# One tile of a delta-rule walk moved into the steps of an expert stage

## The edit

`block_rwkv` walks tiles 0 to 2 only (`HT = 3`, `NL = 1`). Its sync queue writes tile 3's prepared operands (eleven blocks of 128x512) and, when it exists, the state after tile 2 to DRAM. The expert stage reads them back, and the list of late steps begins with tile 3's walk, two head groups of 21 steps each, then its state, output and normalization steps. In this copy of the walk `grow` adds the old value by a product with the identity in PSUM, and ScalarE makes the copy that VectorE's add made. The steps of the output projection and the memory attention follow; the half of w_out's products that needs all of tile 3 waits for it. Row products are now issued three per two steps where there was one a step; the 64 products of w_mq, two a step before, are three a step. A step's slot can hold several entries; TensorE runs one slot before and one after a batch's expert products, where both came before.

```diff
+HT = 3
+NL = NT - HT
...
-        for t in range(NT):
+        for t in range(HT):
...
+            for t in range(HT, NT):
+                spill = dram[f"tile_spill{t - HT}"]
+                kept = [v[:, :, P * t:P * (t + 1)] for v in (m.r, m.kk, m.aa, m.k, m.bon, m.gg)]
...
+            sp.dma_start(dram["state_spill"], m.state[:, 2 * HT, :, :].rearrange("p f k -> p (f k)")).then_inc(S["tile_out"], 16)
+            sp.wait_ge(S["tile_out"], 16 * (11 * NL + 1))
...
+    def products(at, name, first, last, per):
+        while first < last:
+            upto = min(first + (per if isinstance(per, int) else per[at % 2]), last)
+            put(at, name, (first, upto))
+            first = upto
+            at += 1
+        return at
...
+    c = 4
+    for j in range(NL):
+        for q in range(2):
+            put(c, "scores", (j, q))
+            put(c + 1, "masks", (j, q))
+            put(c + 3, "turn", (j, q))
+            put(c + 4, "w1", (j, q))
+            for level in range(1, LEVELS):
+                put(c + 1 + 3 * level, "join", (j, q, level))
+                put(c + 2 + 3 * level, "grow", (j, q, level))
+            put(c + 18, "solve", (j, q))
+            put(c + 19, "apply", (j, q))
+            c += 21
+        a = c - 2
+        for at, name, arg in ((3, "state", (j, 0)), (5, "state", (j, 1)), (7, "out", j), (9, "lnsq", j), (10, "lnvar", j),
+                              (12, "lnroot", j), (13, "lnscale", j), (15, "lnturn", (j, 0)), (16, "lnturn", (j, 1)),
+                              (16, "lnout", j), (19, "reload", j)):
+            put(a + at, name, arg)
...
+    at = products(a + 11, "wo", 0, 8, 1)
+    put(a + 21, "addwo", 0)
+    at = products(max(at, a + 19), "wo", 8, 16, (2, 1))
...
+    at = products(at + 5, "mq", 0, 64, 3)
...
+    at += 21
+    for i in range(4):
+        at = products(at, "mo", 8 * i, 8 * i + 8, (2, 1))
...
+                    for x, level in joins.get(BATCHES * n + b, ()):
+                        pool.wait_ge(S["r_xt0"], x + 1)
+                        if level > 2:
+                            pool.wait_ge(S["r_y_ps"], 5 * x + level - 2)
+                        pool.tensor_tensor(late.bl[level % 2], late.g[:, :, AB, :], spread(m.lvl[level], 1, 4),
+                                           ALU.mult).then_inc(S["r_bl"], 1)
...
+                elif name == "grow":
+                    j, q, level = i
+                    x = 2 * j + q
+                    low = level < LEVELS - 1
...
+                    for e in range(4):
+                        u, v = (late.xt, late.y) if low else (late.y, late.xt)
+                        pe.matmul(ps[:, bank, P * e:P * (e + 1)], m.ident, old[:, e, :], start=True, stop=False)
+                        last = pe.matmul(ps[:, bank, P * e:P * (e + 1)], u[:, e, :], v[:, e, :], start=False, stop=True)
+                    last.then_inc(S["r_x_ps" if low else "r_xt_ps"], 1)
...
-                    for i in (2 * s, 2 * s + 1):
-                        if i < len(steps):
-                            step(*steps[i])
+                    for name, arg in steps[2 * s] if 2 * s < len(steps) else ():
+                        step(name, arg)
                     experts(n, b)
+                    for name, arg in steps[2 * s + 1] if 2 * s + 1 < len(steps) else ():
+                        step(name, arg)
```

More of the change, by code:

```diff
@@ L266, in __init__, with late_w1_alpha @@
         assert c + 3072 <= COLS
+        late.r_kk = [at(1792, 2, RW), at(b[12], 2, RW)]
+        late.r = [at(1792, NF, P), at(b[12], NF, P)]
+        late.aa, late.k, late.bon, late.gg = (at(2816 + RW * i, NF, P) for i in range(4))
+        late.mt, late.dd = at(4864, NF, 2, HD), at(5376, NF, 2, HD)
+        late.r_kk_aak, late.bon_gg, late.tok = at(2816, 2 * RW), at(3840, 2 * RW), at(b[3], 4 * RW)
+        late.vt, late.at_, late.bt, late.kt = (at(b[3] + RW * i, RW) for i in range(4))
+        late.g = at(f2, 4, 4, P)
+        late.bl = [at(f2 + 2048 + 512 * i, 4, P) for i in range(2)]
+        late.x, late.xt, late.y = (at(f2 + 3072 + 512 * i, 4, P) for i in range(3))
+        late.w1 = at(f2 + 4608, 4, HD)
+        assert f2 + 4864 == base
+        late.state = at(c, 2 * NL + 1, NF, HD)
+        late.oi = at(c + 1280, RW)
+        late.ob, late.sq = at(c + 1792, HEADS, HD), at(c + 2304, HEADS, HD)
+        def late_w1_alpha(q, i):
+            lo, hi = f2 + 4608 + HD * i, b[3] + RW + HD * (4 * q + i)
+            return arena[:, lo:2 * hi - lo].rearrange("p (a x) -> p a x", a=2)[:, :, 0:HD]
+        late.w1_alpha = late_w1_alpha
 class Late:
@@ L1458, in late_steps @@
 def late_steps():
[L1460 to L1471, removed]
+    steps = [[] for _ in range(2 * BATCHES * TURNOVER)]
@@ new lines, in normed @@
+    def normed(at, r, out):
+        put(at + 1, "square", 2 * r)
+        put(at + 2, "square", 2 * r + 1)
+        put(at + 3, "var", r)
+        put(at + 5, "root", r)
+        put(at + 6, out, 0)
+        put(at + 7, out, 1)
+        return at + 8
+    at = products(a + 11, "wo", 0, 8, 1)
+    put(a + 21, "addwo", 0)
+    at = products(max(at, a + 19), "wo", 8, 16, (2, 1))
+    put(at, "addwo", 1)
+    at = products(at + 1, "wo", 16, 24, (2, 1))
+    put(at, "addwo", 2)
+    at = products(at, "wo", 24, 32, (2, 1))
@@ new lines, in late_steps @@
+    put(at - 1, "addwo", 3)
+    at = normed(at, 0, "xn")
+    for g in range(4):
+        put(at + g, "mT", g)
+    at = products(at + 5, "mq", 0, 64, 3)
+    for h, keys, exps, probs, turn, vals in ((0, 0, 3, 4, 6, 7), (1, 2, 5, 6, 8, 9), (2, 9, 12, 13, 15, 16),
+                                             (3, 11, 14, 15, 17, 18)):
+        put(at + keys, "keys", 2 * h)
+        put(at + keys + 1, "keys", 2 * h + 1)
+        put(at + exps, "exps", h)
+        put(at + probs, "probs", h)
+        put(at + turn, "pturn", h)
+        put(at + vals, "vals", 2 * h)
+        put(at + vals + 1, "vals", 2 * h + 1)
@@ new lines, in late_steps, with late_joins @@
+    at += 21
+    for i in range(4):
+        at = products(at, "mo", 8 * i, 8 * i + 8, (2, 1))
+        put(at - (i == 3), "addmo", i)
+    at = normed(at, 1, "htok")
+    for g in range(4):
+        put(at + g, "tT", g)
+    return steps[:at + 4]
+def late_joins(steps):
+    joins = {}
+    for i, slot in enumerate(steps):
+        for name, arg in slot:
+            if name == "join" and arg[2] > 1:
+                j, q, level = arg
+                joins.setdefault(i // 2 + 2, []).append((2 * j + q, level))
+    return joins
@@ L1554, in turned_tile, with rows, cols, of_chunk @@
         return dst[:, 4 * (g % 2):4 * (g % 2) + 4, P * (g // 2):P * (g // 2 + 1)]
+    def rows(h):
+        return slice(HD * (h % 2), HD * (h % 2 + 1))
+    def cols(h):
+        return slice(HD * h, HD * (h + 1))
+    def of_chunk(c):
+        return slice(CH * c, CH * (c + 1))
+    def heads(q):
+        return range(4 * q, 4 * q + 4)
+    def four(bank):
+        return ps[:, bank, :].rearrange("p (a b) -> p a b", a=4)
+    RB, AB, RK, AK = range(4)
+    B0, B1, B2 = LATE_BANK, LATE_BANK + 1, LATE_BANK + 2
     with nc.Block() as block:
@@ L1567, in late_slab, with tile_part @@
                     else:
-                        sp.wait_ge(S["m_mo_ps"], 2 * (k - 8) + 2)
+                        sp.wait_ge(S["m_mo_ps"], (k - 8) // 2 * 4 + 3 + k % 2)
                 src = dram[("w_out", "w_mq", "w_mo")[n // 4]]
                 sp.dma_start(late.slab[n % 2], src[:, 2048 * (n % 4):2048 * (n % 4 + 1)]).then_inc(S[f"m_slab{n % 2}"], 16)
+            def tile_part(j, sem, dst, first, last):
+                sp.dma_start(dst, dram[f"tile_spill{j}"][:, RW * first:RW * last]).then_inc(S[sem], 16)
             def load(name, i):
-                if name == "wo" and i in (8, 16, 24):
-                    late_slab(i // 8 + 1)
+                if name == "masks" and i == (0, 1) and NL > 1:
+                    sp.wait_ge(S["r_score_ps"], 2)
+                    tile_part(1, "r_ak_in", tile_ak, 2, 4)
+                elif name == "state" and i == (0, 0) and NL > 1:
+                    sp.wait_ge(S["r_m_ps"], 4)
+                    tile_part(1, "r_tok_in", tile_tok, 7, 11)
+                elif name == "out" and i == 0 and NL > 1:
+                    sp.wait_ge(S["r_state"], 2)
+                    tile_part(1, "r_mt_in", tile_mt, 6, 7)
+                elif name == "out" and i == NL - 1:
+                    sp.wait_ge(S["r_m_ps"], 4 * NL)
+                    late_slab(0)
+                    late_slab(1)
+                elif name == "reload":
+                    sp.wait_ge(S["r_yT"], i + 1)
+                    if i < NL - 1:
+                        tile_part(1, "r_bg_in", tile_bg, 4, 6)
+                    else:
+                        sp.dma_start(late.x1, dram["x"][TA:T, :].rearrange("(t p) d -> p t d", p=P)).then_inc(S["m_x_in"], 16)
+                        sp.dma_start(both(late.km), dram["km_spill"]).then_inc(S["m_km_in"], 16)
```

(55 more changed lines are left out.)

349 lines of the change are left out of this document (316 added, 33 removed).

## The program it belongs to

```python
def step(state, inp):                                  # group A, one token, 8 heads of 64x64
    r_t, w_t, k_t, v_t, kk_t, a_t = inp
    sa = jnp.einsum('bhvk,bhk->bhv', state, -kk_t)
    state = (state * w_t[:, :, None, :] + sa[..., None] * (kk_t * a_t)[:, :, None, :]
             + v_t[..., None] * k_t[:, :, None, :])
    return state, jnp.einsum('bhvk,bhk->bhv', state, r_t)
...
x = x + jnp.concatenate([ya, yb], axis=-1) @ w_out[l]
x = x + mem_xattn(rmsnorm(x, g_mem[l]), rmsnorm(mem, g_memkv[l]), w_mq[l], w_mkv[l], w_mo[l])
x = x + peer(rmsnorm(x, g_ffn[l]), w_pq[l], sub_keys[l], expert_u[l], expert_v[l])
...
u = expert_u[ib]                                       # in peer: gathered rows, 8 heads x 16 a token
hid = gelu(jnp.einsum('td,thkd->thk', tb, u)) * gb
return jnp.einsum('thk,thkd->td', hid, expert_v[ib])
```

## The kernel as it stood

| | |
|---|---|
| median of three runs | 2041.97 us |
| the profiled execution | 2040.55 us |
| its span | 2038.8 us |
| busy: PE, DVE, POOL, ACT | 1446.7, 1263.2, 870.4, 587.7 us |
| DMA | 624.77 MB, of it 536.90 MB gathers |
| chain that ended last | gathers' DMA 38%, PE 10%, DVE 10%, POOL 5% |

### Profiler output for the unedited kernel

One profiled execution on the slowest core, in us unless ns is written; L12 is line 12 of the kernel. 1 busy time (PEld: TensorE's weight loads), 2 busy tenths in 40 slices (PEclk: granted clock), 3 DMA queues, 4 the chain that ended last, 5 costly groups with the idle time before them and its releaser, 6 DMA issues.

```text
span 2038.8 us, 20889 instructions
## 1 busy us (share of the span) xinstructions
PE 1446.7 (71%) x7172; PEld 763.2 (37%) x7172; DVE 1263.2 (62%) x2758; ACT 587.7 (29%) x1412; POOL 870.4 (43%) x657
## 2 busy tenths in 40 slices
PE   7998868887775876887787555766666666675564
PEld 6776758775653222443322211222122222221110
DVE  2333954443234767767877577587777777777764
ACT  5335423333421223224313222122222222222212
POOL 4221522223411444445444345445554554555552
PEclk9998979888896898988898777888888888788767
DMA  5111410002518999999999999999999999999996
GB/s 206 63 62 54 151 44 1 2 1 94 196 51 320 421 421 420 421 418 403 410 421 412 354 410 422 415 412 412 411 421 418 410 414 411 421 413 410 418 412 281
DMA packets 91434, 624.77 MB, mean 306 GB/s; under 512 B 10400, under 2 KB 11424, under 8 KB 19392
## 3 DMA queue, kind: packets, MB, share of 16 engines
q0 software_dynamic: 73728, 536.90, 64.2%
q1 hardware_dynamic: 17600, 86.53, 11.6%
HBM read 613.95 MB, written 5.24 MB: 304 GB/s over the span
## 4 chain that ended last, share of the span: by engine, by line
DMA 38%; PE 10%; DVE 10%; POOL 5%; issue 3%; ACT 2%; DVEq 1%; POOLq 0%; ACTq 0%
DMA arena<-experts,arena 38%; PE ps L1704 9%; DVE arena L2080 6%; POOL arena L1645 5%; ACT arena L1921 1%; PE ps L1666 1%; DVE arena L2006 1%; DVEq L1947 1%; ACT arena L1914 0%; DVE arena L1980 0%; DVE arena L1982 0%; DVE arena L1983 0%; PE ps L1720 0%; POOL arena L1651 0%; DVE arena L1952 0%
## 5 line engine op out<-in xcount | busy, mean ns | idle before, releaser
L1704 PE MATMUL ps<-arena 128*64 128x512 f32 x2048 | 660.8, 779 | 421.3 <-ACT arena L1921 357.3
L1645 POOL DMA_INDIRECT arena<-experts,arena x512 | 603.6, 1179 | 737.9 <-PE ps L1704 607.3
L2080 DVE CUSTOM_DVE_ANT_0 arena<-arena 128x1024 f32<-128x1024 f32 x512 | 649.7, 1280 | 341.9 <-DMA arena<-experts,arena 333.7
L1704 PEld LDWEIGHTS ps<-arena 128*64 128x64 f32 x2048 | 153.4, 164 | 800.2 <-ACT arena L1921 580.1
L1914 ACT ACTIVATE arena<-arena 128x2 f32<-128x2 f32 x256 | 52.2, 204 | 978.9 <-DVE arena L2080 978.7
L1666 PE MATMUL ps<-arena 128*128 128x256 f32 x512 | 168.0, 446 | 4.9 <-PEq L280 4.9
L1921 ACT ACTIVATE arena<-arena 128x64 f32<-128x64 f32 x512 | 150.2, 340 | 8.4
L1666 PEld LDWEIGHTS ps<-arena 128*128 128x128 f32 x512 | 93.8, 209 | 148.7 <-issue 141.1
L993 POOL TENSOR_TENSOR arena<-arena 128x512 f32<-128x512 f32 x40 | 56.2, 1412 | 146.0 <-DVE arena L1063 123.8
L347 POOL TENSOR_TENSOR w_lo<-slab,w_hi_mem 128x2048 fp32r<-128x2048 f32 x11 | 50.3, 4577 | 101.8 <-ACT w_hi_mem L338 101.8
L347 POOL TENSOR_TENSOR w_lo<-slab,w_hi_mix 128x2048 fp32r<-128x2048 f32 (+1 forms) x10 | 46.5, 4645 | 89.3 <-ACT w_hi_mix L338 89.2
(11 more groups left out here) (322 smaller groups left out, 2170.7 us busy)
## 6 DMA issues: line engine op xcount, KB each, us to landing
arena<-w_pq SPq DMA_DIRECT2D x32, 512.0 KB, 8.1
slab<-w_in SPq DMA_DIRECT2D x9, 1024.0 KB, 4.8
arena<-experts,arena POOLq DMA_INDIRECT x512, 13.3
slab<-w_mk SPq DMA_DIRECT2D x4, 1024.0 KB, 4.8
slab<-w_mv SPq DMA_DIRECT2D x4, 1024.0 KB, 4.7
slab<-w_out SPq DMA_DIRECT2D x4, 1024.0 KB, 4.8
slab<-w_mq SPq DMA_DIRECT2D x4, 1024.0 KB, 4.7
slab<-w_mo SPq DMA_DIRECT2D x4, 1024.0 KB, 4.7
```

Source lines behind the costliest of these rows:

```text
L1645: pool.indirect_dma_start(m.ring[g % slots], None, dram["experts"], bass.IndirectOffsetOnAxis(ap=m.idx[n % 2][:, c:c + 1], axis=0)).then_i ...
L1704: last = pe.matmul(ps[W * j:W * (j + 1), ACC + half, :], m.spot[b % 2][:, i, :], m.ring[(TOPK * n + GATHERS * b + i) % slots][:, D + 512 * ...
L2080: last = dve.tensor_tensor_reduce(u, u, m.hrep[t][c % ROWS], 1.0, 0.0, ALU.mult, ALU.add, m.dot[n % 2][:, c:c + 1])
```

## On the chip

The edit saved 1.4% of the run time.

The changed kernel takes 2013.28 us, median of four runs (2010.55 to 2014.18), against 2042.47 for the kernel before beside it: a ratio of 0.9859, 95% interval 0.9842 to 0.9876, 29.2 us less. The predicted time was 2018, in a range of 1998 to 2040.

A forecast was written before the change was run, and what follows sets the result against it. The prediction took the walk itself to bound the front, with TensorE near full, and gathers to bound the expert stage: 2042 - 49 + 7 + 12 + 6 = 2018 us, range 1998 to 2040.

The forecast's parts named there:

- The tile taken off the front, 49 us: Walk ahead of the expert stage: one tile takes 49.6 us there and leaves this path; 49 us taken off.
- the spill's writes would be free: Front walk: the writes of the spill fall on idle DMA engines (share 0.01), so no time was added for them.
- The expert stage bound by gathers, so that lost DMA time is not won back: Expert stage: gathers bound it at DMA share 1.00 to 1.01, 410 to 421 GB/s; lost DMA time is never regained.
- The reload of 2.9 MB, 7 us: Expert stage: reading back eleven blocks of 256 KB, 2.9 MB at 420 GB/s, adds 7 us.
- 12 us lost in the walk because TensorE is full: Late walk in the expert stage: TensorE's load reaches the pace of the gathers, a lasting overload costing an estimated 12 us.
- The balance of 5.1 us of TensorE work a batch against 5.1 us of gathers: Late walk, 21 batches: 2.6 us of TensorE work plus 2.5 of walk a batch, together about the gathers' 5.1 us.
- 2.6 us a batch without the row products: Expert stage: TensorE's work for a batch of two gathers, once the row products are left out, is near 2.6 us.
- The 40.9 us busy in 45: Moved walk: TensorE's busy time read for its old matmuls, taken as about 43 us brought into the stage.
- VectorE was to rise from 70% to about 90%: Expert stage with the late walk: VectorE's busy share rises from 70% to about 90%.
- 6 us for the denser products: Expert stage after the late walk: products at one and a half times the old rate lose an estimated 6 us.
- TensorE was to be 95% busy: Expert stage after the late walk: products at one and a half times the old rate bring TensorE to 95% busy.
- The way to a slower kernel: Expert stage: engines waiting for each other's copies lengthen 21 batches by 2.5 us, products lose 10 more; 2056 us; slower 0.10.

## Review

### Why the prediction was right in time and direction, and where its steps missed

The kernel became faster because one whole tile of the walk left the part ahead of the first gather, where the walk alone set the pace. The first gather comes 50.0 us earlier (591.8 against 641.8 us). The expert stage, from the first gather to the last addition of expert output, takes back 19.7 us of that (1407.1 against 1387.4). With the late walk's steps left out but spill, reload and new list kept, the kernel took 1999.48 us, so the walk's steps cost 13.8 of 2013.28; the stage is then 13.8 us shorter in the trace too. With the new list and all four tiles walked in front it took 2048.88 us, 7.3 more than the kernel before beside it (2041.58). These two costs, 13.8 + 7.3 = 21.1, stand where the prediction had 7 + 12 + 6 = 25. A batch, below, is two gathers of 1 MB with the dot products on VectorE, the small steps on ScalarE and the expert products on TensorE that use them; the walk stretch is the 105 us that begin 55 us behind the first gather.

- **The tile taken off the front, 49 us.** It was read from the distance of two score evictions, two tiles apart. It held: 50.0 us between the first gathers of the two traces, and 48.3 between those of the kernel with only the new list and the one with the late walk's steps left out, whose times lie 49.4 us apart. That the spill's writes would be free agrees with these figures; no run took them out alone.

- **The expert stage bound by gathers, so that lost DMA time is not won back.** It held. The stage grew by 19.7 us, and its walk stretch alone lost 13 us' worth of gathers, at 369 instead of 421 GB/s; the 55 us ahead of it lost 3.4.

- **The reload of 2.9 MB, 7 us.** This step failed. The prediction took all reloaded bytes as bytes added to the gather-bound stage. The reload cost nothing that the runs show, within some 4 us: it is issued ahead of the first gather, behind the copies of the normalized tokens, where other loads had been. The stage moved 572.21 MB with it and 572.30 MB without it, and took 1393.3 and 1394.7 us. What did cost time are the loads that made room: two slabs of w_out, x and the memory's keys and values. Before the change they were issued ahead of the first gather and landed in part before it; now they fall inside the stage, which so moves 2.8 MB more. Put back to their old place, with the walk in front and the new list kept, the kernel took 2043.87 instead of 2048.88 us: 5.0 us, and its stage was 6.2 us shorter. The prediction read neither from the diff nor from the rows that these loads moved. That this term's size, 7 us, lies so near the 7.3 of the new list is luck.

- **12 us lost in the walk because TensorE is full.** The size held (13.8), the reason only in part. Without the identity products, 16.5 us of TensorE's busy time where the prediction had estimated 10, the kernel took 2006.30 us, 7.0 less. With TensorE's work unchanged and VectorE's score evictions and masks cut to a quarter of their columns, 5.6 us of its time, it took 2004.06, 9.2 less. With both cuts it took 1998.62, as without the walk. So VectorE's queue, on which the prediction put no part of this cost, makes the larger part of it by the times (9.2 of 13.8, with intervals of some 3.5 us either way) and by the traces (9.3 of 13.8 us of stage).

  The balance of 5.1 us of TensorE work a batch against 5.1 us of gathers did not come out either: TensorE was busy 87.74 of the walk stretch's 105 us, while the gathers lost 13 us. Its 2.6 us a batch without the row products was too low: with the walk's steps left out and hardly any row products in the stretch TensorE was busy 69.72 of 105 us, 3.4 us a batch, at a mean granted clock of 0.80. With the walk the clock was 0.92, and one matmul of the expert products took 655 instead of 812 ns. So the walk and the rest fitted into less than the sum of their times at the lower clock. (The 40.9 us busy in 45 are 10.03 + 15.00 + 15.00 = 40.0 in the rows, which changes little.) VectorE was to rise from 70% to about 90%; over the walk stretch it stayed at 70% (73.65 of 105 us).

  What counted was one moment between the two head groups (four heads each, walked one after the other). TensorE had been full for 20 us up to the end of the first. Then VectorE had a choice of experts, a dot product, four score evictions and three masks behind one another (busy 9.63 of 10 us), and the next batch's second dot product behind those. TensorE's transposes waited 7.0 us for the masks, and its expert products another 0.88 us for ScalarE, which had waited 3.85 us for that dot product. The gather issue waited 10.4 us for the expert products. The ring of eight slots ran dry for a while: the DMA share of the next slice was 0.51, and 8.0 of the 13 us were lost in 20 us.

- **6 us for the denser products.** Too large. With them, and the loads at their old place, the kernel took 3.1 us more than before (0.8 to 5.5), but its stage was only 1.1 us longer in the trace, and that includes the slot moved behind the expert products; the first gather came 3.4 us later there, a cause that stays open, as that moment lay up to 3.0 us apart in kernels with the same front. TensorE was to be 95% busy; its busiest 50 us behind the walk, from 901.8 us, have 44.71 us (89%), and the gathers run at 420 GB/s there.

- **The way to a slower kernel**, every batch of the walk 2.5 us longer through waits on the other engines' copies, did not come about. The time was lost at few places, most of it between the head groups. Its 2056 us is also not what its terms give: 2042 - 49 + 7 + 21 x 2.5 + 10 = 2062.

### What to carry to other kernels

Work moved under a DMA-bound stage is paid for by the moments in which the ring of buffers runs dry, not by the mean load of an engine. Look for the densest few batches, and follow the instruction that frees a buffer back to what it waits for last: here it was not the transposes ahead of it in TensorE's queue, which waited 7.0 us and stand out in the list of waits, but a dot product behind the masks in VectorE's. Count the bytes inside the bound stage, from its first transfer to its last result, and ask of each new load what it displaces: a reload in an idle spot cost nothing measurable, and the loads that gave way cost 5.0 us. A term can have the right size for the wrong reason, and only a run that moves that item alone tells.

### What was not expected of the hardware

The gathers keep 421 GB/s over 170 us with TensorE busy 82% of the time (138.79 of 170 us). The Trainium skill, "DMA: Bandwidth & Descriptors", section "Specifications", states a fabric ceiling of 435 GB/s and a limit of about 358 GB/s a core for HBM, which it works out as a stack's 716 GB/s over two cores. The trace stays just below the first and above the second. In this case, with one core running, the measurement decides: 421 GB/s, read from HBM for the most part.

TensorE's expert products became shorter when more work was put between them: 655 ns a matmul at a mean granted clock of 0.92 with the walk in the stretch, 812 ns at 0.80 without it. A balance of busy times read at one clock did not hold at the other.

Taking 5.6 us of score evictions and masks off VectorE was worth about as much as taking 16.5 us of products with the identity off TensorE (9.2 and 7.0 us). The four score evictions of a head group take 0.68 us each and the three masks 0.69 us each, 4.8 us in all, about one batch, and they come while the dot products that feed the next batch wait in the same queue.
